# Sums of weight blocks by accumulating transfers instead of VectorE

### Which function is being tuned?

```python
def swiglu(h, w_gate, w_up, w_down):
    return (jax.nn.silu(h @ w_gate) * (h @ w_up)) @ w_down
...
f1 = swiglu(rms_norm(x, ffn1_pre_g[i]), ffn1_w_gate[i], ffn1_w_up[i], ffn1_w_down[i])
```

### What does the change do?

In the seven-product steps VectorE no longer adds weight blocks. GpSimd issues the four sums of a step as transfers from one raw buffer into another that add to what stands there (`accum_op`). Each sum has a semaphore of its own, which a transfer raises by 16; ScalarE's split waits for it. T4's transfer now waits for T2's low part where the addition waited for G2's. GpSimd's other work stays, around the two calls.

```diff
-SUM_T1, SUM_T3, SUM_T2, SUM_T4 = range(1, 5)
-BLOCK_SUM = {K_T1: SUM_T1, K_T2: SUM_T2, K_T3: SUM_T3, K_T4: SUM_T4}
+BLOCK_SUM = {K_T1: 0, K_T3: 1, K_T2: 2, K_T4: 3}
...
+            def weight_sums(f):
+
+                for q in range(FAST):
+                    at, raw = FAST * f + q, raw_set[q % 2]
+                    loads = 16 * (FAST // 2 * f + q // 2 + 1)
+                    pool.wait_ge(block_lo, BLOCKS * at + K_G1 + 1)
+                    pool.wait_ge(block_loaded[q % 2][RAW_U1], loads)
+                    pool.dma_start(raw[RAW_G1], raw[RAW_U1], accum_op=ADD).then_inc(block_sum[BLOCK_SUM[K_T1]], 16)
+                    pool.wait_ge(block_sum[BLOCK_SUM[K_T1]], 16 * (at + 1))
+                    pool.wait_ge(block_loaded[q % 2][RAW_U2], loads)
+                    pool.dma_start(raw[RAW_U1], raw[RAW_U2], accum_op=ADD).then_inc(block_sum[BLOCK_SUM[K_T3]], 16)
+                    pool.wait_ge(block_lo, BLOCKS * at + K_T1 + 1)
+                    pool.dma_start(raw[RAW_G1], raw[RAW_U2], accum_op=ADD).then_inc(block_sum[BLOCK_SUM[K_T2]], 16)
+                    pool.wait_ge(block_sum[BLOCK_SUM[K_T2]], 16 * (at + 1))
+                    pool.wait_ge(block_lo, BLOCKS * at + K_T2 + 1)
+                    pool.wait_ge(block_loaded[q % 2][RAW_G2], loads)
+                    pool.dma_start(raw[RAW_G1], raw[RAW_G2], accum_op=ADD).then_inc(block_sum[BLOCK_SUM[K_T4]], 16)
+            weight_sums(0)
...
+            weight_sums(1)
...
                 if k in BLOCK_SUM:
-                    act.wait_ge(block_sum, 4 * (FAST * f + q) + BLOCK_SUM[k])
+                    act.wait_ge(block_sum[BLOCK_SUM[k]], 16 * (FAST * f + q + 1))
...
-            def add_block(f, q, into, other, loaded):
-
-                raw = raw_set[q % 2]
-                dve.wait_ge(block_loaded[q % 2][loaded], 16 * (FAST // 2 * f + q // 2 + 1))
-                dve.tensor_tensor(raw[into], raw[into], raw[other], ADD).then_inc(block_sum, 1)
...
                 block_split_lo(f, 0, K_G1)
-                make_t1(f, 0)
                 split(22)
-                make_t3(f, 0)
                 split(23)
                 block_split_lo(f, 0, K_T1)
-                make_t2(f, 0)
                 block_split_lo(f, 0, K_T2)
...
                     block_split_lo(f, q, K_G2)
-                    make_t4(f, q)
...
                     if not last:
-                        make_t1(f, q + 1)
-                        make_t3(f, q + 1)
                         block_split_lo(f, q + 1, K_T1)
-                        make_t2(f, q + 1)
```

More of the change, by code:

```diff
@@ L316, in build @@
         block_loaded = [[sem(f"block_loaded{i}_{j}") for j in range(4)] for i in range(2)]
-        block_sum, block_hi, block_lo, block_used = map(sem, ("block_sum", "block_hi", "block_lo", "block_used"))
+        block_sum = [sem(f"block_sum{i}") for i in range(4)]
+        block_hi, block_lo, block_used = map(sem, ("block_hi", "block_lo", "block_used"))
         g1_copied, u_done, t_done, up2_done, silu1_done, gate2_done, silu2_done, up1_done, fast_h = map(sem, (
```

### What did one profiled run look like?

The page is one execution under the profiler, slowest core; times in us unless marked ns, Lnnn a source line. Parts: engine busy times, 40 slices in busy tenths (PEclk is TensorE's granted clock), DMA queues, the critical chain, the costliest instruction groups (busy, mean ns, idle before and its releaser), DMA issues.

```text
span 1051.7 us, 16615 instructions
## 1 busy us (share of the span) xinstructions
PE 1038.6 (99%) x6118; PEld 923.7 (88%) x6118; DVE 785.5 (75%) x1107; ACT 558.4 (53%) x922; POOL 10.0 (1%) x33
## 2 busy tenths in 40 slices
PE   9999999999999999999999999999999999999997
PEld 7889999998888878888888888889999998888886
DVE  6889888864343789796969889899888865454655
ACT  6634444343333558686869846544444344344645
POOL 1000000000002000000000000000000000000000
PEclk9999999999999999999999999999999999999999
DMA  6353423303323233232312122263423305444002
GB/s 213 94 175 106 135 81 106 98 21 111 95 94 100 61 100 90 62 88 58 85 51 61 56 85 81 83 188 108 134 81 105 97 21 162 144 135 159 1 21 80
DMA packets 99948, 100.59 MB, mean 96 GB/s; under 512 B 6672, under 2 KB 82192, under 8 KB 99888
## 3 DMA queue, kind: packets, MB, share of 16 engines
q1 hardware_dynamic: 99472, 99.47, 31.2%
q10 hardware_dynamic: 416, 0.30, 0.1%
HBM read 94.44 MB, written 2.10 MB: 92 GB/s over the span
## 4 chain that ended last, share of the span: by engine, by line
PE 87%; DVE 6%; ACT 4%; issue 2%; DMA 0%; DVEq 0%; ACTq 0%
PE bank L1758 27%; PE bank L1759 27%; PE bank L1760 27%; PE bank L2100 2%; DVE w_r L1110 1%; PE bank L2115 1%; DVE scratch L1656 1%; ACT scratch L847 0%; DVE big L1436 0%; DVE big L1453 0%; PE bank L2064 0%; ACT scratch L845 0%; DVE big L1433 0%; DMA gains<-in_gains 0%; DVE acc L1130 0%
## 5 line engine op out<-in xcount | busy, mean ns | idle before, releaser
L1110 DVE TENSOR_TENSOR w_r<-w_raw,w_r 128x512 fp32r<-128x512 f32 x204 | 138.0, 688 | 134.2 <-ACT w_r L611 128.6
L1758 PE MATMUL bank<-big,w_r 128*128 128x512 f32 (+1 forms) x676 | 236.1, 349 | 0.1
L1759 PE MATMUL bank<-big,w_r 128*128 128x512 f32 (+1 forms) x676 | 235.1, 348 | 0.0
L1760 PE MATMUL bank<-big,w_r 128*128 128x512 f32 (+1 forms) x676 | 235.0, 348 | 0.0
L611 ACT ACTIVATE w_r<-w_raw 128x512 fp32r<-128x512 f32 x204 | 125.3, 627 | 182.4 <-PE bank L1760 179.1
L1758 PE MATMUL bank<-big,xg 128*128 128x256 f32 (+1 forms) x728 | 214.2, 294 | 0.0
L1760 PE MATMUL bank<-big,xg 128*128 128x256 f32 (+1 forms) x728 | 213.7, 294 | 0.0
L1759 PE MATMUL bank<-big,xg 128*128 128x256 f32 (+1 forms) x728 | 213.7, 293 | 0.0
L666 ACT ACTIVATE xg<-over 128x1024 fp32r<-128x1024 f32 x72 | 75.4, 1055 | 143.4 <-DVE over L1199 90.0
L1758 PE MATMUL bank<-xg,w_r 128*128 128x512 f32 x378 | 150.1, 397 | 0.6 <-DVE scratch L1427 0.6
L1759 PE MATMUL bank<-xg,w_r 128*128 128x512 f32 x378 | 147.4, 390 | 0.0
(11 more groups left out here) (204 smaller groups left out, 1270.1 us busy)
## 6 DMA issues: line engine op xcount, KB each, us to landing
w_raw<-in_ffn_w_down SPq DMA_DIRECT2D x88, 256.0 KB, 2.7
over<-in_ffn_w_gate SPq DMA_DIRECT2D x24, 512.0 KB, 4.1
over<-in_ffn_w_up SPq DMA_DIRECT2D x24, 512.0 KB, 5.4
w_raw<-in_w_in SPq DMA_DIRECT2D x36, 256.0 KB, 3.1
w_raw<-in_ffn_w_up SPq DMA_DIRECT2D x24, 256.0 KB, 2.8
w_raw<-in_ffn_w_gate SPq DMA_DIRECT2D x23, 256.0 KB, 2.8
w_raw<-in_ffn_w_up SPq DMA_DIRECT2D x8, 512.0 KB, 5.8
w_raw<-in_ffn_w_gate SPq DMA_DIRECT2D x8, 512.0 KB, 6.8
```

What stands on the lines that cost most here:

```text
L1110: dve.tensor_tensor(w_slot(1, slot, 0, 4 * P), w_raw[:, slot, :], plain(w_slot(0, slot, 0, 4 * P)), SUB).then_inc(w_lo, 1)
L1758: pe.matmul(dst, w_hi_ap, m_hi, start=start, stop=False, skip_group_check=True)
L1759: pe.matmul(dst, w_lo_ap, m_hi, start=False, stop=False, skip_group_check=True)
L1760: return pe.matmul(dst, w_hi_ap, m_lo, start=False, stop=stop, skip_group_check=True)
```

### What were the times without the change?

| | |
|---|---|
| time of the profiled execution | 1053.56 us |
| its span in the trace | 1051.7 us |
| TensorE (PE) busy | 1038.6 us, 99% |
| weight load (PEld) busy | 923.7 us, 88% |
| VectorE (DVE) busy | 785.5 us, 75% |
| ScalarE (ACT) busy | 558.4 us, 53% |
| GpSimd (POOL) busy | 10.0 us, 1% |
| chain that ended last | PE 87%, DVE 6%, ACT 4%, issue 2% |

### What happened to the run time?

Change in run time: +14.8%.

The changed kernel takes 1209.63 us (median of four runs, 1206.85 to 1212.35) against 1053.36 us: 1.148 times as long, 95% interval 1.1454 to 1.1505, or 156 us more.

A forecast was written before the change was run, and what follows sets the result against it. TensorE was taken to bound the seven-product steps at 20.05 us; a loop of 10.0 + 15 = 25 us, plus 1 us for T1, would starve it by about 5.5 us, 14 times: 77 us, so 1130 us, range 1080 to 1185.

The forecast's parts named there:

- the additions were worth nothing: Seven-product steps: taking four additions of 1.22 to 1.24 us from VectorE gains about zero, since TensorE waits for nothing there.
- a loop of dependences would starve TensorE: Seven-product steps: VectorE's fixed order and three dependent transfers make a loop of 25 us against TensorE's 20.05 us.
- the loop with additions at 13.7 us: Loop through VectorE's order before the change: 10.0 us plus three additions of 1.23 us; VectorE's other work fits beside it.
- T1's transfer would take 6 us, 5 and 1 more for the loads beside it: Estimated 5 us per accumulating transfer, from HBM transfers of 4.1 to 5.4 us; T1's starts among four loads, 1 us more.
- the forecast had 14: T1's transfer among the loads of the step after next: 1 us more a step, over 14 step changes.
- the other way out that the prediction named: Transfers inside SBUF land in 3 us, the 19 us loop hides under TensorE's 20.05, time stays 1053 us; within 0.2%: chance 0.10.
- the work between the sums is 10.0 us: Loop without its three sums: five low parts of 1.22 us, one subtraction of 0.69 us, three high parts of 1.06 us.
- 25 us and 1 us against 20.05: Per seven-product step: loop of 25 us plus 1 us for T1's transfer against TensorE's 20.05 us, put at about 5.5 us.
- the upper end of the range: Whole kernel: 1185 us at most, said to hold sums of about 4 to 7 us each.
- the first step of a stage loses nothing: First seven-product step of each stage: weights are ahead, so no loss; only seven step changes a stage were counted.
- 5.5 us a gap: Loss per step change, seven in each of two stages: 14 x 5.5 = 77 us.

### Why was the prediction right in its cause and wrong in its size?

The prediction was 1130 us with a range of 1080 to 1185; measured were 1209.63 us against 1053.36 us before.

*That the additions were worth nothing: right.* VectorE's busy time fell from 785.5 to 704.9 us and TensorE, 100% busy in the seven-product steps before, had nothing to gain.

*That a loop of dependences would starve TensorE: right, and this is the main cause.* The low part of G1 releases the sum T1, its split T2, its split T4, and only behind T4's low part, in VectorE's order, comes the next G1. With the sums on VectorE the turns, from the low part of one step's G1 to that of the next, went at TensorE's step, 20.16 us in the mean, and VectorE still waited for products in them; with the transfers a step takes 29.8 us in the mean, and TensorE waits. The same transfers beside VectorE's own sums, waited for by nobody, left the time at 1053.92 us. With T4 alone by a transfer the turns stay at TensorE's pace and the kernel at 1054.81 us; with T2 and T4 by transfers a step takes 23.1 us in the mean and the kernel 1107.07 us. The prediction put the loop with additions at 13.7 us, with VectorE's other work beside it. That work stands in the same order: VectorE was busy 44.11 of 50 us, 17.7 us a step, and one turn needed up to 18.25 us. The forecast does not use this number.

*That T1's transfer would take 6 us, 5 and 1 more for the loads beside it: this is the step that failed.* It took 8.5 us in the median, up to 9.9. T1 is released just when the buffers of the step before come free, so in six of the eight steps of a stage it shares the transfer engines with four loads of 512 KB. With those loads cut to a sixteenth T1 took 4.8 us, a step 26.7 us in the mean and the kernel 1163.81 us: 46 of the 156 us are this contention, where the forecast had 14. The two other sums in the loop were sized well, 4.9 and 4.6 us against 5, and no sum landed in under 4.5 us, so the other way out that the prediction named, transfers of 3 us hidden under TensorE, did not come about. The Trainium skill, "DMA: Bandwidth & Descriptors", section "Issuing engines are not separate DMA queues", says that transfers started by different engines run on the same 16 DMA engines and interleave; T1's 8.5 us beside the loads and 4.8 us with them cut to a sixteenth agree. The same page of the Trainium skill, section "Anatomy of one DMA — SWDGE (gpsimd) path", gives a fit of 2.0 us and the bytes over 436 GB/s, from which 3.2 us for 512 KB is an estimate; the accumulating transfers took 4.5 us at the least, and the measurement decides.

*That the work between the sums is 10.0 us: too small by 1.1 us.* One turn, from one low part of G1 to the next, took 30.09 us after the change (from 123.95 to 154.04). T1 took 9.53 us of it, up to the issue behind it, and the two others about 9.5; 11.1 us are left. The handing over to GpSimd was left out: 0.36, 0.35 and 0.68 us from the ends of the low parts of G1, T1 and T2 to the issues they release (125.17 to 125.53, 137.12 to 137.47, 144.73 to 145.41). There were two slips as well. 25 us and 1 us against 20.05 are 5.95, not 5.5. And the upper end of the range does not follow from its own sums: three sums of 7 us make a loop of 31 us, 10.95 us over the step, and 14 of these give 1207 us, not 1185. The three sums measured were 6.0 us each in the mean of their medians, inside the 4 to 7 us that the range was said to hold.

*That the first step of a stage loses nothing: wrong.* In the first stage T2's transfer ran there beside loads of the first steps, 9.6 us, the longest T2 of all, and TensorE waited 5.64 us for the low part behind it. T4's low part came at 90.90 us against 82.38 before, 8.5 us late. No run took those loads away.

*The sum again.* In the first stage the products that end a step, from the first to the seventh, stood 29.7 us apart (117.4 to 295.5 in six steps) against 19.9 (99.1 to 218.3). Seven gaps of 9.8 us and 8.5 us of the first step are 77 us, and the seventh product does stand 77 us later than before; in the second stage it stands 155 us later (1004.8 against 849.3), which is nearly all of the 156 measured. The forecast was 5.5 us a gap and nothing for the first step.

*TensorE's clock.* In some of the waits the granted clock fell; the kernel's mean is 0.953 against 0.997. TensorE's busy time grew by 47.1 us with it, but in each of the two stages the trace names a product as VectorE's last releaser only twice, 3.6 us in all, and as that of ScalarE's splits once and twice. So by the rows the slower products filled waiting time and were hardly a cause; no run kept the clock up to show it apart.

### What carries over to other kernels?

Work that is off the critical path is worth nothing to remove, but it may stand in a loop of dependences that is already nearly a step long: before a sum, copy or addition is moved to a transfer, add up the whole loop through every engine's order and see how much more it can take. The time that one turn took, here 19.68 and 20.64 us, does not tell this, because the slowest engine sets it; take off the waits for that engine, which leaves at most 18.25 us of the first here. One of the transfers still fitted in, two did not. Then look at what the same event releases: a transfer that starts when buffers come free shares the transfer engines with the loads that start for the same reason, and its landing time is that under load (8.5 us), not the quiet one (4.8 us).

### What did the runs show of the hardware?

The accumulating transfers, from SBUF to SBUF, held the transfer engines longer for their bytes than the loads from HBM: in the changed kernel 33.56 MB took 14.8% of the engines' span of 1205.6 us, 178 us or 188 GB/s, the loads' queue 99.47 MB in 26.9%, 324 us or 307 GB/s. No run has a plain transfer between the same buffers, so whether the adding is the reason is not shown. And 48 such transfers beside the kernel before, with the transfer engines 0.88 busy, slowed no product that shows: 419 products in 50 us as without them.

In one of its waits TensorE's granted clock fell, and when it resumed it ran at the lower of its two levels, 1.2 GHz, for some microseconds. Windows after, around the wait from 140.30 to 144.78 us; the third number from the end is the granted clock (1.00 is 2.4 GHz):

```profile
142.00:144.00 2.00, 0.00 (x0) 0.00 (x0) 0.51 (x1) 1.59 (x2) 0.00 (x0) 0.74 0.00 0
144.00:146.00 2.00, 1.22 (x5) 1.23 (x6) 2.00 (x3) 2.00 (x4) 0.59 (x1) 0.50 0.03 8
146.00:148.00 2.00, 2.00 (x11) 2.00 (x11) 2.00 (x3) 0.36 (x1) 0.29 (x1) 0.50 0.67 129
...
150.00:152.00 2.00, 2.00 (x19) 2.00 (x19) 0.84 (x1) 1.93 (x3) 0.00 (x0) 1.00 0.00 0
```

At 0.50 the products start 0.21 us apart, at 1.00 0.12 us. Behind the wait before this one, 2.39 us until 137.17 us, the granted clock had stayed at 1.00.
